# Sample sparse attention: compression products over both key groups at once, keys and values on the two column halves

## The diff under test

`compress` multiplies the weights of one kind with the columns of both groups in one product of 126 columns. Keys go to the lower 64 partitions of `cps`, values to the upper 64, and the groups lie side by side. Its two halves split the 16 positions, not the kinds. VectorE brings the results back to the old layout (groups on the partition halves) as it adds the position term.

```diff
-                def compress(m, k):
-                    act_c.after(pe, m, f"tc{2 * k + 1}")
-                    dve_t.after(pe, m, f"tc{2 * k + 1}")
-                    if m and k == 0:
-                        dve_c.after(pe, m - 1, "vcf")
-                        dve_s.after(pe, m - 1, "i2")
+                def compress(m, half):
+                    if half == 0:
+                        act_c.after(pe, m, "tc3")
+                        dve_t.after(pe, m, "tc3")
+                        if m:
+                            dve_c.after(pe, m - 1, "vcf")
+                            dve_s.after(pe, m - 1, "i2")
                     n_win = NCMP if m else PE0 + 1
-                    for j in range(NJ):
-                        for g in range(2):
-                            last = pe.matmul(cps[HD * g:HD * g + HD, k * VC0:k * VC0 + n_win], wc[:, k, j, :],
-                                             xT[:, 2 * k + g, j:j + 8 * (n_win - 1) + 1:8], start=j == 0, stop=j == NJ - 1)
-                    if k:
+                    for j in range(half * NJ // 2, (half + 1) * NJ // 2):
+                        for k in range(2):
+                            last = pe.matmul(cps[HD * k:HD * k + HD, 0:2 * VC0].rearrange("p (g n) -> p g n", g=2)[:, :, 0:n_win],
+                                             wc[:, k, j, :], xT[:, 2 * k:2 * k + 2, j:j + 8 * (n_win - 1) + 1:8],
+                                             start=j == 0, stop=j == NJ - 1)
+                    if half:
                         pe_c.did(last, "comp")
...
+                rows = lambda a: slice(HD * a, HD * a + HD)
                 def compressed(m):
-                    step = stepper(dve_c, m)
                     pe_c.after(dve, m, "comp")
                     if m == 0:
-                        dve.tensor_copy(peb[:, :], cps[:, PE0:PE0 + VC0 + 1:VC0]).then_inc(pe_ev, 1)
-                        dve.wait_ge(pe_ev, 3)
-                    step("kcf", dve.tensor_scalar(kcf[:, :], cps[:, 0:NCMP], peb[:, 0:1], None, ALU.add))
-                    dve_c.did(dve.tensor_scalar(vcf[:, :], cps[:, VC0:VC0 + NCMP], peb[:, 1:2], None, ALU.add), "vcf")
+                        for k in range(2):
+                            for g in range(2):
+                                dve.tensor_copy(peb[rows(g), k:k + 1], cps[rows(k), PE0:PE0 + 1]).then_inc(pe_ev, 1)
+                        dve.wait_ge(pe_ev, 6)
+                    for name, k, out in (("kcf", 0, kcf), ("vcf", 1, vcf)):
+                        for g in range(2):
+                            last = dve.tensor_scalar(out[rows(g), :], cps[rows(k), VC0 * g:VC0 * g + NCMP],
+                                                     peb[rows(g), k:k + 1], None, ALU.add)
+                        dve_c.did(last, name)
+                    dve_c.after(dve, m, "kcf")
                     dve_c.did(dve.tensor_tensor(sqk[:, :], kcf[:, :], kcf[:, :], ALU.mult), "sqk")
```

## What the kernel has to compute

```python
def compress_blocks(k_raw, v_raw, cmp_w, cmp_pe, kn_cmp):
    T = k_raw.shape[1]
    nc = (T - CMP_BLK) // CMP_STRIDE + 1                       # 63
    idx = jnp.arange(nc)[:, None] * CMP_STRIDE + jnp.arange(CMP_BLK)[None, :]
    def comp(x, w, pe):
        blocks = x[:, idx] + pe[:, None, :]
        return jnp.einsum('bnlgd,lde->bnge', blocks, w.reshape(CMP_BLK, HEAD_DIM, HEAD_DIM))
    kc = rms_norm(comp(k_raw, cmp_w[0], cmp_pe[0]), kn_cmp)
    vc = comp(v_raw, cmp_w[1], cmp_pe[1])
    return kc, vc, jnp.arange(nc) * CMP_STRIDE + CMP_BLK - 1
```

## Baseline

| | |
|---|---|
| time, median of 3 | 1812.09 us |
| profiled execution: own time, span | 1809.21 us, 1807.4 us |
| mean granted TensorE clock | 0.94 |
| PE busy, whole kernel | 1582.9 us (88%) |
| DVE busy, whole kernel | 871.1 us (48%) |
| compression products, 674.5 to 848.8 us | 1152 records, 70.6 us busy |
| VectorE idle until a compression ended | 47.9 us, 8 times |

### Profiler output for the unedited kernel

One profiled execution on the slowest core, in us unless ns is written; L12 is line 12 of the kernel. 1 busy time (PEld: TensorE's weight loads), 2 busy tenths in 40 slices (PEclk: granted clock), 3 DMA queues, 4 the chain that ended last, 5 costly groups with the idle time before them and its releaser, 6 DMA issues. The chain is left out here.

```text
span 1807.4 us, 30589 instructions
## 1 busy us (share of the span) xinstructions
PE 1582.9 (88%) x10840; PEld 919.2 (51%) x10841; DVE 871.1 (48%) x2355; ACT 575.3 (32%) x1157; POOL 167.5 (9%) x223
## 2 busy tenths in 40 slices
PE   6999999999996879998998888979998598899980
PEld 3555555555555556776555655644554333333320
DVE  1545556555654324444576655553333444334435
ACT  1122212221121222332676655541111044344430
POOL 0111011110110001111000000000000011001104
PEclk9999999999996989999699999999999699999995
DMA  9201011001045655551554544132326268887217
GB/s 310 100 27 38 30 42 39 20 30 37 30 165 197 223 152 138 132 172 53 170 193 156 159 141 136 38 105 87 109 88 224 78 220 288 282 289 234 81 59 296
DMA packets 134817, 242.44 MB, mean 134 GB/s; under 512 B 22442, under 2 KB 104538, under 8 KB 134170
## 3 DMA queue, kind: packets, MB, share of 16 engines
q1 hardware_dynamic: 122826, 176.33, 30.7%
q0 software_dynamic: 8176, 51.39, 8.4%
q10 hardware_dynamic: 3696, 13.13, 1.8%
HBM read 199.63 MB, written 70.53 MB: 149 GB/s over the span
## 5 line engine op out<-in xcount | busy, mean ns | idle before, releaser
L410 PE MATMUL p_acc<-sa_room,p_hT 128*128 128x384 f32 (+2 forms) x1152 | 423.4, 522 | 12.8 <-DMA b_s<-in_state_b 5.8
L410 PEld LDWEIGHTS p_acc<-sa_room,p_hT 128*128 128x128 f32 x1152 | 217.3, 192 | 193.1 <-issue 103.3
L2458 PE MATMUL m_hid<-m_w,m_xT 128*64 x400 | 180.3, 604 | 18.4 <-ACT m_xT L2560 17.1
L2460 PE MATMUL m_hid<-m_wo,m_xT 128*64 128x512 f32 x400 | 180.3, 605 | 0.0
L2391 PE MATMUL m_acc<-m_wo,m_catT 128*128 128x512 f32 (+1 forms) x288 | 135.1, 625 | 9.6 <-DVE m_st L2712 5.8
L1267 ACT ACTIVATE pa_p<-pa_p,pa_nb 128x64 f32<-128x64 f32 (+8 forms) x192 | 123.5, 644 | 37.8 <-DVE pa_nb L1302 36.5
L2458 PEld LDWEIGHTS m_hid<-m_w,m_xT 128*64 128x64 f32 x400 | 55.0, 139 | 135.5 <-issue 135.5
L1183 PE MATMUL pa_tp<-pa_ident,pa_p 128*128 128x128 f32 (+1 forms) x660 | 105.6, 290 | 10.5 <-ACT pa_pT L1256 6.9
L1256 ACT ACTIVATE pa_pT<-pa_tp 128x512 f32<-128x512 f32 (+2 forms) x144 | 74.4, 537 | 83.5 <-PE pa_tp L1183 83.1
L2479 PE MATMUL m_acc<-m_w,m_hT 128*64 x200 | 92.7, 607 | 5.7 <-ACT m_hT L2570 5.2
L1183 PEld LDWEIGHTS pa_tp<-pa_ident,pa_p 128*128 128x128 f32 (+1 forms) x660 | 69.8, 141 | 49.5 <-issue 20.1
(11 more groups left out here) (381 smaller groups left out, 2396.5 us busy)
## 6 DMA issues: line engine op xcount, KB each, us to landing
m_w<-in_moe_w SPq DMA_DIRECT2D x48, 1024.0 KB
sa_room<-in_cache_a SPq DMA_DIRECT2D x16, 1536.0 KB
out_a_s<-in_cache_a POOLq DMA_DIRECT2D x8, 3048.0 KB
sc_x<-in_cache_c SPq DMA_DIRECT2D x64, 256.0 KB, 4.0
tmp_ys<-m_cat ACTq DMA_DIRECT2D x13, 512.0 KB, 6.3
sa_room<-in_w_in SPq DMA_DIRECT2D x3, 2048.0 KB, 17.3
sa_room<-in_w_in SPq DMA_DIRECT2D x4, 1536.0 KB, 13.7
tmp_ys<-m_x ACTq DMA_DIRECT2D x12, 512.0 KB, 6.3
```

Of the source, the lines that this page charges most:

```text
L410: last = pe.matmul(bank(i, c)[:, 0:cw], hT[i % 2][:, k, :], w[c][:, k, :], start=k == 0, stop=k == KD - 1)
L2458: pe.matmul(hid[s][0:HALF, :], xT[:, k, 0:HALF], w13[:, bass.ds(e % WB * KD + k, 1), :].rearrange("p o n -> p (o n)"), start=first, stop=last)
L2460: done = pe.matmul(hid[s][HALF:P, :], xT[:, k, HALF:P], low13[:, k, :], start=first, stop=last)
```

## Forecast, written ahead of the run

The prediction took the sample sparse attention to be bounded by TensorE. It summed 5.7 us of waits plus 2 for adds minus 2 won on products to about 5 us, and predicted 1816 us, range 1803 to 1822.

## Timing with the edit

The kernel now needs 1.2% more time.

| | before | changed |
|---|---|---|
| time, median | 1811.24 us (4 runs, 1809.66 to 1812.22) | 1832.64 us (4 runs, 1828.79 to 1837.31) |
| ratio to before | | 1.012 (95% interval 1.0098 to 1.0142) |
| span of the profiled execution | 1807.4 us | 1827.0 us |
| mean granted clock, whole span | 0.94 | 0.932 |
| the stage: first product to the prompt attention's first | 668.96 to 858.50, 189.5 us | 668.77 to 878.27, 209.5 us |

The kernel became 1.2% slower, and all of it lies in the stage that was touched: it grew by 20.0 us, the span by 19.6 us. What runs after it is only shifted: the first product of the mixing stage began at 1219.62 and now begins at 1239.52.

A forecast was written before the change was run, and what follows sets the result against it.

The forecast's parts named there:

- The strided read paces the products: Compression products: reading every eighth element sets the pace, so 126 columns take 110 to 115 ns; some 2 us won.
- The strongest way to the other side: Compression products: weight load or issue sets the pace, a half takes 2.0 us, kernel near 1788; chance of faster 0.25.
- The first half waits for the fourth copy: Before each sequence's compression: about 0.4 us lost seven times, 1.4 in the last and first sequence, 5.7 us together.
- The adds are pipelined: DVE's offset adds after compression: four half-partition instructions replace two, near 0.28 us each but overlapping; 0.2 us per sequence, 2 us.

## Looking back

### Why the prediction had the direction and missed the size

The forecast was 1816 us, range 1803 to 1822; measured were 1832.64 us, against 1811.24 before. The main cause of the slowdown is the split of VectorE's adds into four instructions: put alone into the kernel before, it took 1832.33 us against 1810.56, as much as the whole change, and the stage grew by 18.4 us, against 20.0 with the whole change. It costs through a wait of 0.54 us in front of TensorE's next products, and through the granted clock, which falls to 0.50 behind that wait in part of the sequences. With TensorE kept busy by useless transposes during the wait, the changed kernel took 1818.85 us and its stage 196.9 us instead of 209.5.

Not all of these 12.6 us are part of the 20.0 us that the stage had grown. In the first sequence, up to the next one's first compression product, the filled kernel took 21.5 us and the changed one 25.4; the kernel before took 22.9, for it too ran at 0.50 there (687.5 to 691.5 us). By my estimate the clock's part of the growth is 9.1 us in three middle sequences and about 1 us in the first (25.4 - 22.9, less the 1.3 us by which its wait had grown), half of the 20.0. The other half is the length of the waits.

The direction was right, at a chance of 0.50, but mostly for another reason than the one forecast: of the two added waits, the one for the fourth copy was priced rightly at 5.7 us, and the one for the adds, the main one, at 2 us.

Point by point:

- *The strided read paces the products, so 126 columns take 110 to 115 ns and some 2 us are won.* The pace held; the win was smaller. A record took 111.6 ns, one of the two halves of a sequence's products 3.86 us instead of 3.93, and from its start to the next product's 3.80 instead of 3.86, 1.1 us over 18 halves. With both waits taken away a middle sequence took 20.65 us against 20.67, so next to nothing of that arrives. With adjacent columns the same products took 54.5 ns a record. And half the clock did not slow the strided read: in the kernel before with only the wait for the fourth copy added, the last sequence's 128 records took 7.72 us although the clock was 0.50 for their first 3.1 us, against 7.67 in the kernel before at full clock. The Trainium skill's page "SBUF — State Buffer" says under "Specifications (TRN2)" that full bandwidth needs at least two hits in a line of 16 bytes; the read here takes one 4-byte element in every 32 bytes, and the runs agree, with a factor of 2.05 (111.6 / 54.5).
- *The strongest way to the other side: loads or issue pace the products, 1788 us.* It did not hold. The number of loads fell by half, and a half of the products still took 3.86 us.
- *The first half waits for the fourth copy: 5.7 us.* This held: with this wait alone put into the kernel before, it took 1816.45 us against 1810.56 (1.4 to 8.7 us more by the interval), and a middle sequence grew by 0.5 us. In the changed kernel the wait is 0.39 us in a middle sequence, 1.39 in the last, as forecast, and 0.88 in the first, where 1.4 was the estimate.
- *The adds are pipelined: 0.2 us a sequence, 2 us in all.* This is the step that failed. First its size: four adds of 64 partitions ran one behind the other at 0.29 us each, as long as one add of 128 partitions (0.28), so the squares started 1.22 us behind the first add where they had started 0.52 behind it (747.64 to 748.16 us). TensorE waited 0.54 us, and with the adds alone a full-clock sequence took 0.55 us more, against 0.2 forecast. In the first sequence, with four copies of the position term as well, it waited 2.38 us instead of 1.12. Second, and larger: the sum had no term for the clock. Each fall behind that wait cost 3 us in the changed kernel (24.6 us a sequence instead of 21.57), 9.1 us in three sequences. The sum itself was added up loosely (5.7 + 2 - 2 is 5.7, or 1817.8 us, and not 1816), which is no part of the miss.

The page "TensorE: Matmul & The Clock Gate" of the Trainium skill says under "What's actually happening" that a monitor sets the clock by how busy the engine has been recently. The filled run agrees: the waits stayed as long, the engine was busy in them, and the clock held in its middle sequences. With the adds alone and the same filling it fell once, late in the stage, behind a wait of 1.77 us for a transfer that nothing filled.

What stays open is which waits bring the clock down. The wait of 0.54 us in front of the squares did it in three of the changed kernel's seven middle sequences. A wait of 0.63 us at another place, in every middle sequence of the kernel before, did not. With the wait of 0.39 us in front of the compression alone the clock held in the first five middle sequences and fell in the sixth, behind a further wait of 0.48 us for a transfer. The falls differ between runs, so how much of the 21 us is clock differs with them.

### What to carry to other kernels

A rearrangement over partitions that splits an instruction in two can double its time: here 64 partitions took 0.29 us and 128 took 0.28. Where TensorE waits for it, price it at the full duration of each instruction and not at a share. When a change adds a short wait to a nearly full TensorE, put a term for the granted clock into the sum: look at the granted clock of single stretches and at the length of one and the same product in each of them. And before products are merged to save loads, compare the length of a record with that of a product that reads adjacent columns: if the read paces it, merging gives next to nothing, as here, and the layout of the operand is the thing to look at. What a layout with adjacent columns would cost to make was not tried.

### What the runs showed that I had not expected

- Added waits of half a microsecond (0.52 to 0.54 us) were followed by the lower clock in part of the sequences, 0.50 from 736.70 to 742.80 us in the changed kernel, although the kernel before waits 0.63 us at another place in every middle sequence and keeps full clock there.
- Useless transposes in the wait made the changed kernel 13.8 us faster (1832.64 to 1818.85).
- The strided read costs the products a factor of two: with adjacent columns the stage took 174.2 us, 35 less than the changed kernel, although the clock fell in three of its seven middle sequences, in one of them during a wait of 3.40 us for a transfer.
